# SSD chunk states and two block inverses inside the gate projection; z and gate activated where they are read

## The edit

Each half of a projection unit now takes a pair task (units 0 to 6) and a chunk state (units 1 to 5). The pair task's decay matmuls come ahead of its key products, and its key products use one bank instead of two. The states lie in holes of another tile. The inverses of chains 0 and 1 run on VectorE during units 7 to 15, and chain 2 in steps 2 to 17 of the SSD outputs. The diagonal blocks are loaded during the projection, by the sync queue and, for two sets, by ScalarE's queue. z and gate are stored as they are and Silu is applied after they are read back. The query sums, gate rows and the half selector also move into the projection's units. Tiles are placed anew. The core of the diff:

```diff
+        hole = [at(f"hst{n}", 36 + 24 * n, (P, KB * TOK)) for n in range(2)]
+
+        def state_at(slot):
+
+            return v3(hole[slot // 4], KB)[:, 2 * (slot % 4):2 * (slot % 4) + 2, 0:CTX]
...
+        def task_behind(b, half):
+
+            i = 2 * b + half - 1
+            return i if 0 <= i < 2 * NCH else None
+
+        def state_behind(b, half):
+
+            n = 2 * b + half - 2
+            return n if 0 <= n < 10 else None
...
+            def load_diagonals(t, d):
+
+                if t < 4:
+                    c = GSEQ[d][t]
+                    for s in (d, d + 2):
+                        sp_.wait_ge(at_stored[s], 16 * (c + 1))
+                for q in (d, d + 2):
+                    x, p0 = block_at(q, t)
+                    for r in range(4):
+                        sp_.dma_start(UB[x][p0 + 4 * r:p0 + 4 * r + 4, :].rearrange("j (i n) -> j i n", i=32),
+                                      diagonal(at_dram[pair_of(q, t)], r).rearrange("i j n -> j i n")).then_inc(ub_loaded[x], 16)
...
             for b in range(16):
                 zg_load(b)
-                if b >= 5:
-                    store_pair(b - 5)
-            store_pair(11)
+                for half in range(2):
+                    i = task_behind(b - 3, half)
+                    if i is not None:
+                        store_pair(i)
+                if b == 5:
+                    sp_.wait_ge(v_stored, 16)
+                if 5 <= b < 9:
+                    load_diagonals(b - 5, 0)
+                if b == 9:
+                    load_diagonals(2, 1)
+                    load_diagonals(3, 1)
+                if b == 10:
+                    for s in range(4):
+                        sp_.wait_ge(at_stored[s], 16 * 6)
+                    for s in range(2):
+                        sp_.wait_ge(qk_stored[s], 16 * 8)
+                if 10 <= b < 14:
+                    load_diagonals(4 + (b - 10) // 2, b % 2)
...
+            def chunk_state(n):
+
+                t, d = n // 2, n % 2
+                c = SSEQ[d][t]
+                pe.wait_ge(xw_ready, n + 1)
+                if n:
+                    pe.wait_ge(st_taken, n)
+                for gr in range(2):
+                    mm = pe.matmul(bank[3][64 * gr:64 * gr + 64, :], btm[:, c * P + 64 * gr:c * P + 64 * gr + 64],
+                                   xwb[n % 2][:, 512 * gr:512 * gr + 512], start=True, stop=True)
+                mm.then_inc(st_full, 1)
...
+            def zg_half(b, half):
+
+                u, k = JOB["zg"].u0 + b, b % 2
+                if half == 0:
+                    if b < 2:
+                        pe.wait_ge(cb_ready, conv_ops(33 + b))
+                    else:
+                        pe.wait_ge(out_taken, b - 1)
+                    pe.wait_ge(hi_ready, u + 1)
+                    pe.wait_ge(lo_ready, u + 1)
+                for s in range(4 * half, 4 * half + 4):
+                    w_hi, w_lo = whi[k][:, s * P:(s + 1) * P], wlo[k][:, s * P:(s + 1) * P]
+                    pe.matmul(bank[k][:, :], w_hi, hh[:, s, CTX:TOK], start=s == 0, stop=False)
+                    pe.matmul(bank[k][:, :], w_hi, hl[:, s, CTX:TOK], start=False, stop=False)
+                    mm = pe.matmul(bank[k][:, :], w_lo, hh[:, s, CTX:TOK], start=False, stop=s == KB - 1)
+                if half == 1:
+                    mm.then_inc(unit_done, 1)
...
+                for half in range(2):
+                    zg_half(b, half)
+                    if task_behind(b, half) is not None:
+                        pair_task(task_behind(b, half))
+                    if state_behind(b, half) is not None:
+                        chunk_state(state_behind(b, half))
+                if b == 7:
+                    pe.wait_ge(qk_ready, 16)
+                    gate_transposes(range(2, 6), bank[5])
+                if b >= 8:
+                    query_sums(b - 8)
...
-            gate_transposes(range(2, 6), bank[2])
-            for n in range(10):
-                t, d = n // 2, n % 2
-                c = SSEQ[d][t]
-                need(xw_ready)
-                need(st_taken, 1, lag=2)
-                for gr in range(2):
-                    mm = pe.matmul(bank[n % 2][64 * gr:64 * gr + 64, :], btm[:, c * P + 64 * gr:c * P + 64 * gr + 64],
-                                   xwb[n % 2][:, 512 * gr:512 * gr + 512], start=True, stop=True)
-                mm.then_inc(st_full, 1)
-            pe.wait_ge(st_taken, 10)
...
+            def first_diagonals(t):
+
+                c = GSEQ[1][t]
+                for s in (1, 3):
+                    act.wait_ge(at_stored[s], 16 * (c + 1))
+                if t == 0:
+                    act.wait_ge(st_full, 10)
+                for q in (1, 3):
+                    x, p0 = block_at(q, t)
+                    for r in range(4):
+                        src = at_dram[pair_of(q, t)][32 * r:32 * r + 32, :].rearrange("i (j n) -> i j n", j=4)[:, :, 32 * r:32 * r + 32]
+                        act.dma_start(UB[x][p0 + 4 * r:p0 + 4 * r + 4, :].rearrange("j (i n) -> j i n", i=32),
+                                      src.rearrange("i j n -> j i n")).then_inc(ub_loaded[x], 16)
...
                 split_hi(act, job.u0 + b + 1, (b + 1) % 2, KB)
+                if task_behind(b, 0) is not None:
+                    pair_decays(task_behind(b, 0))
                 act.wait_ge(unit_done, b + job.u0 + 1)
                 if b >= 2:
                     act.wait_ge(zg_stored[b % 2], 16 * (b // 2))
-                act.activation(stg[b % 2][:, :], bank[b % 2][:, :], ACT.Silu).then_inc(out_taken, 1)
+                act.activation(stg[b % 2][:, :], bank[b % 2][:, :], ACT.Identity).then_inc(out_taken, 1)
                 act.wait_ge(out_taken, b + 1)
                 act.dma_start(zg_dram[b], stg[b % 2][:, :]).then_inc(zg_stored[b % 2], 16)
-                if 1 <= b <= 12:
-                    pair_decays(b - 1)
-                for h in {12: (0, 1, 2), 13: (3, 4, 5), 14: (6, 7)}.get(b, ()):
-                    query_square(h)
+                if task_behind(b, 1) is not None:
+                    pair_decays(task_behind(b, 1))
+                if b in (6, 7):
+                    first_diagonals(b - 6)
+                if 7 <= b < 15:
+                    query_square(b - 7)
+                if 8 <= b < 12:
+                    if b == 8:
+                        act.wait_ge(gates_full, 3)
+                        act.wait_ge(xw_ready, 10)
+                    gate_rows((b - 6,), bank[5][:, (b - 8) * P:(b - 7) * P])
+                if b == 12:
+                    half_selector()
...
+            def z_gate(b):
+
+                if b == 0:
+                    act.wait_ge(back_loaded, 16)
+                act.activation(blk(zs, b), blk(zs, b), ACT.Silu).then_inc(z_silu, 1)
...
+            act.wait_ge(back_loaded, 32)
+            for h in range(GH):
+                act.activation(blk(gate, h), blk(gate, h), ACT.Silu).then_inc(gate_silu, 1)
...
-                    dve.tensor_tensor(AT1[slot][:, :], bank[2 + i % 2][:, :], DEC[slot][:, :], ALU.mult).then_inc(at_ready, 1)
+                    dve.tensor_tensor(AT1[slot][:, :], bank[2][:, :], DEC[slot][:, :], ALU.mult).then_inc(at_ready, 1)
...
+            def state_scaled(n):
+
+                d, c = n % 2, SSEQ[n % 2][n // 2]
+                if n == 0:
+                    dve.wait_ge(sil_ready, conv_ops(34))
+                elif n >= 2:
+                    dve.wait_ge(st_full, n - 1)
+                dve.tensor_tensor(xwb[n % 2][:, :].rearrange("p (h e) -> p h e", h=SH), xtm[:, c * D:(c + 1) * D].rearrange("p (h e) -> p h e", h=SH),
+                                  scal4(xw[:, dcol(d, c):dcol(d, c) + SH], 64), ALU.mult).then_inc(xw_ready, 1)
+
+            def state_added(n):
+
+                t, d = n // 2, n % 2
+                c = SSEQ[d][t]
+                slot = lambda t: state_at(d * 4 + (t - 1) % 4)
+                dve.wait_ge(st_full, n + 1)
+                if t == 0:
+                    dve.tensor_copy(slot(0), h4(bank[3][:, :], 2)).then_inc(st_taken, 1)
+                    return
+                dve.wait_ge(st_taken, n)
+                for e in range(2):
+                    o = (d * NCH + c) * 8 + 4 * e
+                    ins = dve.tensor_tensor(h4(htmp[:, e * CTX:(e + 1) * CTX]), h4(slot(t - 1)[:, e]), scal4(etb[:, o:o + 4], 64), ALU.mult)
+                after(ins)
+                dve.tensor_tensor(slot(t), h4(htmp[:, :], 2), h4(bank[3][:, :], 2), ALU.add).then_inc(st_taken, 1)
...
+            for b in range(16):
+                split_lo(dve, job.u0 + b + 1, (b + 1) % 2, KB)
+                if b == 0:
+                    dve.wait_ge(v_stored, 16)
+                    dve.wait_ge(sil_ready, conv_ops(34))
+                    ev = et[:, :].rearrange("p (x h) -> p x h", h=NH)
+                    for gr in range(2):
+                        after(dve.tensor_copy(etb[64 * gr:64 * gr + 64, :].rearrange("p (x h) -> p x h", h=8),
```

(132 more changed lines are left out.)

37 lines of the change are left out of this document (8 added, 29 removed).

## The program it belongs to

```python
z_l, xbc_l, dt_l, qkv_l, gate_l, a_l, b_l = split_cols(p_lat)
...
# ssd_scan: states of the chunks of 128 tokens, and their recurrence
states = jnp.einsum('bcqhn,bcqh,bcqhp->bchpn', B_c, jnp.exp(acum[:, :, -1:] - acum), xdt)
def step(h, inp):
    s, d = inp
    h_next = h * d[:, :, None, None] + s
    return h_next, (h if return_y else None)
y = (jnp.einsum('bcijh,bcjhp->bcihp', scores, xdt)
     + jnp.einsum('bcihn,bchpn->bcihp', C_c, h_prev) * jnp.exp(acum)[..., None])
...
# gdn_scan: a unit lower triangular system per chunk, direction and head
kk = jnp.einsum('bchik,bchjk->bchij', k_beta, kc) * decay
tmat = (jnp.eye(Q, dtype=jnp.float32) + jnp.where(strict, kk, 0.0)).astype(jnp.float32)
sol = lax.linalg.triangular_solve(tmat, rhs, left_side=True, lower=True, unit_diagonal=True)
...
# outputs
v = (y.reshape(bsz, n, SSD_DINNER) * jax.nn.silu(z)).astype(jnp.float32)
(rmsnorm(o, g) * jax.nn.silu(gate.reshape(bsz, n, GDN_HEADS, GDN_HEADDIM)))
```

## Baseline

| | |
|---|---|
| time, median of 3 | 2509.65 us |
| profiled execution | 2517.8 us |
| its span | 2516.0 us |
| mean granted TensorE clock | 0.952 |
| TensorE busy | 2324.7 us (92%) |
| VectorE busy | 1356.3 us (54%) |
| ScalarE busy | 1004.6 us (40%) |
| TensorE's share of the chain that ended last | 77% |

### One profiled run, no edit

One profiled execution on the slowest core, in us unless ns is written; L12 is line 12 of the kernel. 1 busy time (PEld: TensorE's weight loads), 2 busy tenths in 40 slices (PEclk: granted clock), 3 DMA queues, 4 the chain that ended last, 5 costly groups with the idle time before them and its releaser, 6 DMA issues.

```text
span 2516.0 us, 31010 instructions
## 1 busy us (share of the span) xinstructions
PE 2324.7 (92%) x12406; PEld 1849.4 (74%) x12406; DVE 1356.3 (54%) x2098; ACT 1004.6 (40%) x1616; POOL 149.0 (6%) x108
## 2 busy tenths in 40 slices
PE   3899899978799999999999899999999899999997
PEld 2788787744478777888877658888888657888885
DVE  8566683469677535444445654434444564434445
ACT  3445456723342734223354354222234454322222
POOL 0000000000000020000030301000002301000002
PEclk8989999975599999999999999999999999999998
DMA  6233524621364432323222102223233101232232
GB/s 242 101 110 108 193 84 135 217 51 38 84 181 130 142 97 83 100 96 97 93 98 82 53 7 95 96 97 100 93 94 106 59 26 59 93 101 93 100 96 80
DMA packets 114495, 252.26 MB, mean 100 GB/s; under 512 B 45040, under 2 KB 45808, under 8 KB 113584
## 3 DMA queue, kind: packets, MB, share of 16 engines
q1 hardware_dynamic: 103008, 229.82, 28.2%
q10 hardware_dynamic: 11344, 20.45, 2.5%
HBM read 225.07 MB, written 25.17 MB: 99 GB/s over the span
## 4 chain that ended last, share of the span: by engine, by line
PE 77%; DVE 10%; ACT 4%; issue 4%; DMA 3%; SPq 2%; POOL 0%; DVEq 0%; ACTq 0%
PE bank L1255 18%; PE bank L1257 18%; PE bank L1256 18%; PE bank L933 4%; DVE cacc L2065 1%; DMA raw<-in_s_qkvx 1%; PE bank L1417 1%; PE bank L1406 1%; PE bank L1087 1%; PE bank L932 1%; PE bank L393 1%; PE bank L394 1%; PE bank L395 1%; DMA modw<-in_w_mod 1%; DVE smal L2605 1%
## 5 line engine op out<-in xcount | busy, mean ns | idle before, releaser
L1705 ACT ACTIVATE whi<-raw 128x1024 fp32r<-128x1024 f32 (+1 forms) x267 | 277.7, 1041 | 929.2 <-PE bank L1257 924.8
L1255 PE MATMUL bank<-ahi,whi 128*128 128x512 f32 x1152 | 455.3, 395 | 8.9 <-DVE alo L2468 6.0
L1256 PE MATMUL bank<-alo,whi 128*128 128x512 f32 x1152 | 451.3, 392 | 0.0
L1257 PE MATMUL bank<-ahi,wlo 128*128 128x512 f32 x1152 | 450.8, 391 | 0.0
L2348 DVE TENSOR_TENSOR wlo<-raw,whi 128x1024 fp32r<-128x1024 f32 (+1 forms) x267 | 327.4, 1226 | 132.7 <-ACT whi L1705 132.2
L1255 PE MATMUL bank<-bhi,whi 128*128 128x512 f32 x736 | 286.6, 389 | 0.0
L1256 PE MATMUL bank<-blo,whi 128*128 128x512 f32 x736 | 286.4, 389 | 0.0
L1257 PE MATMUL bank<-bhi,wlo 128*128 128x512 f32 x736 | 286.3, 389 | 0.0
L1255 PEld LDWEIGHTS bank<-ahi,whi 128*128 128x128 f32 x1152 | 217.9, 189 | 59.6 <-issue 10.6
L1256 PEld LDWEIGHTS bank<-alo,whi 128*128 128x128 f32 x1152 | 218.1, 189 | 46.1 <-issue 1.4
L1257 PEld LDWEIGHTS bank<-ahi,wlo 128*128 128x128 f32 x1152 | 218.0, 189 | 45.7
(11 more groups left out here) (432 smaller groups left out, 3731.4 us busy)
## 6 DMA issues: line engine op xcount, KB each, us to landing
raw<-in_s_gu SPq DMA_DIRECT2D x88, 512.0 KB, 3.3
raw<-in_s_qkvx SPq DMA_DIRECT2D x34, 512.0 KB, 4.6
late_modw<-in_w_mod SPq DMA_DIRECT2D x32, 512.0 KB, 3.8
raw<-in_s_up SPq DMA_DIRECT2D x32, 512.0 KB, 3.3
raw<-in_s_down SPq DMA_DIRECT2D x32, 512.0 KB, 3.3
raw<-in_s_dn SPq DMA_DIRECT2D x32, 512.0 KB, 3.3
raw<-in_s_win SPq DMA_DIRECT2D x24, 512.0 KB, 3.3
raw<-in_s_zg SPq DMA_DIRECT2D x16, 512.0 KB, 4.1
```

The source lines that it names most:

```text
L1255: pe.matmul(out, w_hi, x_hi, start=start, stop=False)
L1256: pe.matmul(out, w_hi, x_lo, start=False, stop=False)
L1257: return pe.matmul(out, w_lo, x_hi, start=False, stop=stop)
L1705: act.activation(whi[u % 2][:, 0:width[u + 2] * P], raw[u % 2][:, 0:width[u + 2] * P], ACT.Identity).then_inc(hi_ready, 1)
```

## Expected

Bound by TensorE in the gate projection and a half-clocked mix of engines behind it. 2510 - 9 (states, inverses) - 7 (output chunks) + 4 (Silu) gave about 2498; with the upside weighed, 2495 us was predicted, range 2468 to 2508.

## Measured

The kernel now needs 1.5% less time.

The changed kernel takes 2472.2 us, the median of 4 runs (2470.63 to 2474.71), against 2508.86 us before: ratio 0.9851, 95% interval 0.9838 to 0.9864. That is 36.7 us less. The profiled execution took 2470.89 us, its span is 2469.1 us, and the mean granted clock rose from 0.952 to 0.967.

A forecast was written before the change was run, and what follows sets the result against it.

The forecast's parts named there:

- an upside of 25 us in the output chunks: SSD output chunks: some 25 us more gained if they keep the full clock they enter with; one chance in four.
- should come down to the 27 us of the fourth, about 7 us in all: Four SSD output chunks: they lose VectorE as their limit and fall to the fourth's 27 us, gaining about 7 us.
- 9 - 4 = 5: Terms outside the output chunks: about 9 us gained by states and inverses under the projection, 4 us charged for moved Silu.
- 9 us forecast: Gate projection: the 26 us state stage goes, less 12 for state matmuls and 5 for a late inverse, leaving about 9.
- 12 were charged: Gate projection: state matmuls return to TensorE there; L1024 showed 16.6 us for 40 records at a mixed clock, 12 charged.
- The 5 us charged for a late split: Gate projection: first inverse waits for diagonal blocks loaded around unit 7, with the next split behind it; 5 us charged.
- The cause named: Gate projection: the first inverse waits for the last diagonal blocks and the next split sits behind it; 5 us charged.
- The rival price: Projection: VectorE waits for diagonals, TensorE half-clocked for half the remaining units; about 25 us lost, 2523 us; slower given 0.09.
- TensorE mostly waiting there: Chunk-state stage, first scaled input to first output matmul: about 26 us in which TensorE mostly waits.
- 4 us charged: Moved Silu: part of the gate's eight activations and a table load burden ScalarE at 840 to 880 us; 4 us, z included.

## Looking back

### Why the prediction missed the size

Forecast were 2495 us and a gain of 15 us; measured were 2472.2 us and 36.7 us. The direction was right. The time lies inside the range of 2468 to 2508 us, beside the 2473 us that the sum gives with an upside of 25 us in the output chunks, to which one chance in four was given.

**Main cause.** The four SSD output chunks take 91.0 us in the profile where they took 116.9 us, because VectorE no longer carries the elimination of chains 0 and 1 beside them and carries chain 2 earlier. Put VectorE's former load back into the changed kernel, and it takes 2497.2 us: 25.0 of the 36.7 us are gone and the chunks take 114.2 us. The load makes TensorE wait for the masked decay products (11.9 us before, 2.2 us after, 9.3 us with the load back), and with these waits the granted clock of every chunk was 0.56 to 0.64 before. After, the last two chunks ran at 0.82 and 1.00, in 19.2 and 18.1 us. This is shown in one direction: the load is enough to lose the 25 us. Cutting all three chains to one element an operation in the kernel before, with the states left in place, won 19.3 us in the median of ten executions, but three of them won only about 1 us; cutting chains 0 and 1 alone won 6.9 us in the median of seven.

**The step that failed: the chunks "should come down to the 27 us of the fourth, about 7 us in all".** The fourth chunk was taken as the floor. It was itself held at a clock of 0.62, with VectorE busy 19.85 of its 27.5 us. After the change it took 18.1 us, at the full clock and with no elimination. The prediction had this as an upside of 25 us "if the output chunks keep the full clock that they enter with" and gave it one chance in four. That was 25 us on top of the 7, so 32 for the chunks, where the runs show 25 to 26; and the picture was not what happened: the first chunk stood at 0.70 on average, the second ran at 0.50 for 28.4 us with TensorE busy 27.69 of them, and the clock rose for good in the third. It was won back inside the stage, not kept from the entry. That the total came within 1 us of 2473 is luck: the chunks gave about 7 us less than the upside had, and the rest of the change 11.6 us where 9 - 4 = 5 were forecast.

**Waits and clock together.** Either alone holds a chunk near 28 us. VectorE was busy 27.4 and 27.5 us in the first two chunks of before, so at no clock could they have taken less than that. At 0.50 a chunk takes 28.5 us with VectorE busy only 11.38 us (first chunk with chain 2 put back beside the last two), against 18.1 us at 1.00 with it busy 9.97 us (last chunk after the change): the clock alone is worth 10.4 us a chunk. In the last two chunks of before VectorE was busy 24.1 and 19.9 us, so the rest of their 29.7 and 27.5 us is not its work; those two gave 10.5 and 9.4 us of the profile's 25.9, the first two 4.9 and 1.1. With chain 2 alone put back beside the last two the kernel took 2476.1 us, so by the medians its place is worth 3.9 of the 25.0 us and the load of chains 0 and 1 the other 21.1. The rows also divide the gain: TensorE's busy time for the same matmuls of the four chunks went from 101.35 to 84.50 us, 16.9 of the 25.9 us, which is the clock, and its idle time from 15.55 to 6.50 us, the other 9.0. With the load put back it is busy 101.33 us again.

The traces show how the two hang together. In the third chunk of the kernel before, TensorE waits 2.62 us for the masked decay products, the granted clock falls in this wait, from 1.00 to 0.50, and it stays there to 647 us, in the opening of the next chunk, with TensorE busy nearly throughout:

```profile
621.02 0.69 PE L1068 MATMUL bank<-wmat,xtm 128*64 128x128 f32 x4 [2.62 <-DVE wmat L2265]
```

```profile
620.20:646.70 26.50, 24.97 (x138) 14.26 (x138) 20.33 (x52) 10.18 (x35) 0.00 (x0) 0.50 0.04 6
```

After the change one such wait is left, in the first chunk; the clock falls at 548 us, just behind it, and stays at 0.50 into the opening of the third chunk, where it rises and holds:

```profile
546.59 0.44 PE L1120 MATMUL bank<-wmat,xtm 128*64 128x128 f32 x4 [2.23 <-DVE wmat L2384]
```

```profile
548.60:592.60 44.00, 42.57 (x230) 23.85 (x230) 33.15 (x83) 16.06 (x55) 0.00 (x0) 0.50 0.00 1
593.10:623.10 30.00, 27.92 (x288) 16.45 (x282) 18.43 (x42) 18.09 (x61) 0.00 (x0) 1.00 0.14 36
```

In the profiles of before, of after and of the kernel with the load put back, the clock falls eight times inside the chunks in such a wait or just behind it (the waits are 1.03 to 2.92 us long), once more behind the wait for the last state, and rises nine times, each time 5 to 8 us into a chunk. This order is read from the traces, and no run tests a wait by itself. It is no fixed rule either: with chains 0 and 1 cut in the kernel before, a wait of 1.92 us in the first chunk left the clock at 1.00 in one execution, and in another a rise came 15 us into a chunk.

The Trainium skill, in "TensorE: Matmul & The Clock Gate", Part 1, tells of two clocks, 1.2 GHz when idle and 2.4 GHz when busy. The rows at 0.50 and at 1.00 are those levels. But the second chunk after the change, 28.4 us at 0.50 with TensorE busy 27.69 us, does not fit a rule by which being busy releases the clock, and here the measurement decides.

**States and inverses under the projection: 9 us forecast, 12 to 14 measured.** With VectorE's load put back the kernel still gains 2508.8 - 2497.2 = 11.6 us, which is what all the rest of the change is worth. In the profile the stretch from the projection before to the first chunk went from 166.8 to 152.3 us, 14.5 less: the state stage of 25.5 us is gone, and the stretch ahead of it grew by 11.0. The state matmuls are 10.8 of these (12 were charged, from a row at a mixed clock). The 5 us charged for a late split were nothing in net: TensorE waited 5.1 us for split weights in the projection, but 5.4 us before the change too. The cause named, an inverse that waits for the last diagonal blocks with the next split behind it, cost TensorE 0.91 us; 3.54 us came from ScalarE, which issues eight of these loads for 5.76 us before it can split the weights that VectorE waits for. The prediction had no term for the barrier: the last store of z and gate ahead of it took 6.00 us to land, 2.01 before. The rival price, in which late diagonals would drag the clock down for half of the remaining units, did not come: in the changed kernel 460 to 480 us stood at 0.83, and 480 to 523 us at 1.00, with TensorE busy 42.09 of 43 us.

**The state stage as a cause of the low clock.** The prediction had TensorE mostly waiting there; by its records it was busy 16.55 of 25.52 us, at a mean clock of 0.67. The chunks behind it ran at 0.56 to 0.64, so it was the strongest rival cause. Computing the ten states a second time in their old place in the changed kernel cost 22.3 us: the chunks began 27.3 us later and took 87.6 us. So a stage ahead of them is not enough to slow them. This does not settle the entry altogether: with the load cut from the kernel before, states in place, the times scattered from 2481 to 2508 us (all chains cut) and from 2485 to 2512 us (two chains cut), and the mean clock from 0.951 to 0.965, so there the clock is not always won back. The executions above 2500 us have no trace, and what decides it stays open.

**Silu after reading back: 4 us charged, none measured.** From the first state update of the delta rule to the split of the output projection it is 151.7 us before and after. ScalarE's timeline of the kernel after:

```profile
787.45 1.28 ACT L1863 ACT_TABLE_LOAD   x1
...
795.37 1.06 ACT L1786 ACTIVATE whi<-raw 128x1024 fp32r<-128x1024 f32 x1 [1.31 <-PE bank L1308]
```

The gate's table load and eight Silu end at 793 us, and ScalarE then waits 1.31 us for TensorE anyhow. Before the change, in the same timeline, it waited 4.16 us at that point:

```profile
840.52 1.06 ACT L1705 ACTIVATE whi<-raw 128x1024 fp32r<-128x1024 f32 x1 [4.16 <-PE bank L1257]
```

The activations went into idle time. The busy share of 840 to 880 us, from which the charge was read, was that of the stretch behind this wait. z's Silu does stand on the chain of waits, with 0.97 us, in a stretch that became 1.6 us shorter all the same.

### What to carry to other kernels

Before the fastest of several like stretches is taken as the floor, read its granted clock: at 0.6 it is no floor. Work that another engine does beside a stretch of short dependent matmuls can be charged twice, once where it makes TensorE wait and again by the clock at which TensorE then runs: here 9.0 us of idle time and 16.9 us of slower matmuls. So look for the granted clock behind each wait, as a wait of 2.23 us was followed by 44 us at 0.50. Where such an engine has room under a dense projection, that is the place for the work; the loads that feed it are better not issued by the engine that splits the next weights, which cost TensorE 3.54 us here.

### What was not expected of the hardware

TensorE stayed at 0.50, the lower of its two levels, for 28.4 us while its records show it busy 27.69 us (second chunk after the change) and for 28.5 us while busy 27.74 us (first chunk with chain 2 put back beside the last two), and in both kernels the mean was above 0.80 in the next chunk. What it did ahead of the first chunk, by stretches of the kernel after:

```profile
480.00:523.00 43.00, 42.09 (x211) 35.47 (x211) 39.50 (x123) 20.59 (x45) 0.00 (x0) 1.00 0.46 140
523.00:532.00 9.00, 3.13 (x19) 2.66 (x17) 3.08 (x8) 0.60 (x1) 0.00 (x0) 0.78 0.83 320
```

The barrier, 9 us in which TensorE is busy 3.13 us, ends 43 us at the full clock. After that the clock was up from 538 to 548 us in the first chunk, fell again, rose in the opening of the third and was 1.00 in the fourth. Executions of one kernel can also differ in this: with all three chains cut to one element an operation in the kernel before, seven executions took 2480.9 to 2493.3 us at a mean clock of 0.960 to 0.965 and three took 2507 to 2508 us at 0.952.
